# A hybrid decoder layer on eight cores: the sample's rows moved from fifth to third of five blocks

**Profile.** One profiled execution on the slowest core, in us unless ns is written; L12 is line 12 of the kernel. 1 busy time (PEld: TensorE's weight loads), 2 busy tenths in 40 slices (PEclk: granted clock), 3 DMA queues, 4 the chain that ended last, 5 costly groups with the idle time before them and its releaser, 6 DMA issues.

```text
span 1946.1 us, 33545 instructions; the slowest of 8 cores (1919.6 to 1946.1 us)
## 1 busy us (share of the span) xinstructions
PE 1493.1 (77%) x13424; PEld 729.0 (37%) x13424; DVE 849.2 (44%) x1517; ACT 770.0 (40%) x1368; POOL 98.1 (5%) x136
## 2 busy tenths in 40 slices
PE   3655557778889979897899797878996775789945
PEld 1312453333345424333454243334542323444432
DVE  1427233236844442568344426573434265343231
ACT  3524333455633334655333436643432424401221
POOL 0230001000000010000000000000001011000000
PEclk9676556989899989898999798989997867889956
DMA  9999936995212144322132433212212765123397
GB/s 204 167 128 191 107 43 130 157 175 134 87 67 110 67 163 140 119 91 83 53 123 96 160 105 128 92 66 88 93 73 102 245 186 154 45 55 122 121 291 244
DMA packets 88837, 243.52 MB, mean 125 GB/s; under 512 B 29680, under 2 KB 56688, under 8 KB 72560
## 3 DMA queue, kind: packets, MB, share of 16 engines
q0 software_dynamic: 63056, 71.80, 23.0%
q1 hardware_dynamic: 21024, 138.12, 21.1%
q10 hardware_dynamic: 4608, 31.46, 4.7%
HBM read 252.65 MB, written 48.44 MB: 155 GB/s over the span
## 4 chain that ended last, share of the span: by engine, by line
PE 54%; DVE 15%; ACT 11%; DMA 10%; issue 9%; POOL 1%; ACTq 0%; SPq 0%; DVEq 0%; POOLq 0%
PE ps L1026 12%; PE ps L1014 10%; PE ps L982 6%; PE ps L590 4%; DMA sb_yring<-wbf 3%; PE ps L993 3%; PE ps L703 2%; DMA sb_xring<-wbfx 2%; DMA wbf<-w_b_out 2%; DMA sb_xring<-w_in 1%; PE ps L791 1%; PE ps L867 1%; PE ps L779 1%; DVE sb_arx L1525 1%; PE ps L785 1%
## 5 line engine op out<-in xcount | busy, mean ns | idle before, releaser
L1014 PE MATMUL ps<-sb_hT,sb_yring 128*128 128x512 bf16 (+1 forms) x1280 | 265.5, 361 | 19.1 <-ACT sb_hT L1324 7.3
L1026 PE MATMUL ps<-sb_yring,sb_ary 128*128 128x512 bf16 (+1 forms) x1088 | 263.4, 391 | 6.3 <-DMA sb_yring<-wbf 6.1
L1651 DVE TENSOR_TENSOR sb_ary<-sb_ary 128x512 bf16<-128x512 f32 (+1 forms) x160 | 95.3, 597 | 205.1 <-ACT sb_ary L1331 204.0
L1331 ACT ACTIVATE sb_ary<-ps 128x512 f32<-128x512 f32 (+1 forms) x160 | 83.2, 522 | 239.4 <-PE ps L1014 225.7
L982 PE MATMUL ps<-sb_hT,sb_yring 128*128 128x512 bf16 (+1 forms) x640 | 154.7, 395 | 22.9 <-DMA sb_yring<-wbf 12.5
L703 PE MATMUL ps<-sb_hT,sb_xring 128*128 128x512 bf16 (+1 forms) x560 | 129.2, 387 | 50.1 <-DMA sb_xring<-w_in 20.5
L1014 PEld LDWEIGHTS ps<-sb_hT,sb_yring 128*128 128x128 bf16 x1280 | 106.4, 104 | 140.2 <-issue 47.8
L1026 PEld LDWEIGHTS ps<-sb_yring,sb_ary 128*128 128x128 bf16 (+1 forms) x1088 | 102.4, 101 | 130.1 <-issue 26.6
L1626 DVE SCALAR_TENSOR_TENSOR sb_ary<-sb_ary,ps 128x512 f32<-128x512 f32 (+1 forms) x80 | 47.5, 594 | 228.1 <-PE ps L982 172.0
L1658 DVE TENSOR_TENSOR sb_ary<-sb_ary,ps 128x512 f32<-128x512 f32 (+1 forms) x68 | 46.8, 688 | 150.6 <-PE ps L1026 150.6
L590 PE MATMUL ps<-sb_hT,sb_xring 128*128 128x512 bf16 (+1 forms) x480 | 95.8, 358 | 20.8 <-DMA sb_xring<-wbfx 14.1
(11 more groups left out here) (272 smaller groups left out, 2312.1 us busy)
## 6 DMA issues: line engine op xcount, KB each, us to landing
sb_yring<-wbf SPq DMA_DIRECT2D x90, 1024.0 KB, 6.0
sb_yring<-wbf SPq DMA_DIRECT2D x40, 768.0 KB, 6.2
sb_xring<-wbfx ACTq DMA_DIRECT2D x28, 1024.0 KB, 5.1
wbf<-w_up POOLq DMA_DIRECT2D x8, 1024.0 KB, 23.7
wbf<-w_down POOLq DMA_DIRECT2D x8, 1024.0 KB, 26.0
sb_ary<-xp POOLq DMA_DIRECT2D x16, 512.0 KB, 8.1
y_p<-sb_ary POOLq DMA_DIRECT2D x16, 512.0 KB, 4.4
sb_xring<-w_in POOLq DMA_DIRECT2D x7, 1024.0 KB, 18.3
```

The source lines that it names most:

```text
L1014: m = e.matmul(p, wu[:, k, (fb % 4) * 128:(fb % 4 + 1) * 128], h[:, k, 0:n], start=k == 0, stop=k == 7)
L1026: m = e.matmul(p, Y.aT[:, k, i * 128:i * 128 + r], wd[k // 8][:, k % 8, :], start=k == 0, stop=k == 15)
L1331: e.activation(Y.rl[s % 2][:, 0:n], pst[next(bank)][:, 0:n], AF.Relu)._wait_ge(*on("up_mm", b, s)).then_inc(*inc("rl", b, s))
L1651: e.tensor_tensor(Y.aT[:, s % 16, 0:n], rl, rl, ALU.mult)._wait_ge(*on("rl", b, s)).then_inc(*inc("aT", b, s))
```

**Starting point.**

| | before |
|---|---|
| median of 3 runs | 1963.38 us (1952.08 to 1989.85) |
| profiled execution | 1947.67 us, span of its slowest core 1946.1 us |
| TensorE matmul busy | 1493.1 us (77%) |
| VectorE / ScalarE busy | 849.2 us (44%) / 770.0 us (40%) |
| HBM | 252.65 MB read, 48.44 MB written |
| chain that ended last | PE 54%, DVE 15%, ACT 11%, DMA 10%, issue 9% |

**Computes.**

```python
h = rmsnorm(x) ; u = h @ W_in          # 2048 HGRN2 + 1792 RWKV-7 + 2048 gate columns
o_a, s_a = hgrn2(u_a, s_a)             # 4 heads, state 128x128, chunks of 64 rows, state carried
o_b, s_b = rwkv7(u_b, u_b_prev, s_b)   # 8 heads, state 64x64, token shift, state carried
x = x + (sig(u_ga) * (o_a @ W_a) + sig(u_gb) * (o_b @ W_b)) @ W_out
x = x + relu(rmsnorm(x) @ W_up)**2 @ W_down     # 1024 -> 4096 -> 1024
y = rmsnorm(x)                         # also returned: both states and the last normalised row
```

**Modification.** The order of blocks becomes prompt 0, prompt 1, sample, prompt 2, prompt 3. A prompt block's chunk numbers now come from a field `c0` instead of its position. The branch of prompt 2 is issued beside the sample's dense part, with a share of 0.5 where every other period has 0.65; the dense part of the last prompt block is issued alone at the end. The states that a prompt block hands on skip the sample's block, and the loads of the block behind the sample wait until the sample's RWKV states are stored.

```diff
-SAMPLE = 4
+SAMPLE, LAST = 2, 4
...
-Group = collections.namedtuple("Group", "id n tiles rows csz nch nci nlev is_s")
-GR = [Group(b, 512, [4 * b + i for i in range(4)], 128, 64, 8, 2, 5, False) for b in range(4)] + [Group(4, 64, [16], 64, 4, 16, 1, 1, True)]
+Group = collections.namedtuple("Group", "id n tiles rows csz nch nci nlev c0 is_s")
+GR = [Group(b + b // SAMPLE, 512, [4 * b + i for i in range(4)], 128, 64, 8, 2, 5, 8 * b, False) for b in range(4)]
+GR.insert(SAMPLE, Group(SAMPLE, 64, [16], 64, 4, 16, 1, 1, None, True))
...
-def run_period(branch, dense):
+def run_period(branch, dense, share):
...
-        credit += (room or 1.0) * DENSE_PER_PART
+        credit += (room or 1.0) * share
...
-DENSE_PER_PART = 0.65
+
+PROMPT_SHARE, SAMPLE_SHARE = 0.65, 0.5
...
         def after_rwkv(e, g):
             e.wait_ge(*on("oTb", g.id, 3))
-            if g.id == 3:
-                e.wait_ge(*on("o_wkp"))
+            if g.is_s:
+                for q in range(4):
+                    e.wait_ge(*on(f"o_wks{q}"))
...
         def pool_norm_in(e, g):
-            e.wait_ge(*on("chain_pe.y", 8 * g.id - 1))
+            if g.id - 1 == SAMPLE:
+                after_rwkv(e, GR[SAMPLE])
+            else:
+                e.wait_ge(*on("chain_pe.y", GR[g.id - 1].c0 + 7))
...
-                run_period(pe_branch(e, GR[b]) if b < NBLK else (), pe_dense(e, GR[b - 1]) if b else iter(()))
+                run_period(pe_branch(e, GR[b]) if b < NBLK else (), pe_dense(e, GR[b - 1]) if b else iter(()), SAMPLE_SHARE if b - 1 == SAMPLE else PROMPT_SHARE)
```

More of the change, by code:

```diff
@@ L281, in hgrn_buffers @@
             return B
-        HB = [hgrn_buffers(512, False)] * 4 + [hgrn_buffers(64, True)]
+        HB = [hgrn_buffers(512, False)] * 4
+        HB.insert(SAMPLE, hgrn_buffers(64, True))
         def rwkv_buffers(n, is_s):
@@ L325, in rwkv_buffers @@
             return B
-        RB = [rwkv_buffers(512, False)] * 4 + [rwkv_buffers(64, True)]
+        RB = [rwkv_buffers(512, False)] * 4
+        RB.insert(SAMPLE, rwkv_buffers(64, True))
         Y = SimpleBuffers()
@@ L350, in after_norm @@
             e.wait_ge(*on("hT", g.id, len(g.tiles) - 1))
-            if g.id == 3:
+            if g.id == LAST:
                 e.wait_ge(*on("o_shp"))
@@ L452, in pool @@
                         pool_res_in(e, GR[b - 1])
-                    if b == 3:
+                    if b == LAST:
                         e.wait_ge(*on("hf", 15))
@@ L475, in pool @@
                         e.wait_ge(*on("wkp_sb"))
-                        e.dma_start(out=wk_p.rearrange("h i k -> i h k"), in_=RB[0].ysq[0][0:64, :].rearrange("p (h k) -> p h k", h=8)).then_inc(*land("o_wkp"))
+                        e.dma_start(out=wk_p.rearrange("h i k -> i h k"), in_=RB[LAST].ysq[0][0:64, :].rearrange("p (h k) -> p h k", h=8)).then_inc(*land("o_wkp"))
                     if g.is_s:
                         pool_rwkv_states(e)
-                    else:
+                    if b != LAST:
                         pool_norm_in(e, GR[b + 1])
@@ L524, in pool_y_out @@
                 e.dma_start(out=dst, in_=Y.xres[0:g.rows, i, :]).then_inc(*land(f"o_y{i}", g.id))
-            if g.is_s:
-                e.wait_ge(*on("o_y0", g.id))
+            if g.id == LAST:
+                for i in range(len(g.tiles)):
+                    e.wait_ge(*on(f"o_y{i}", g.id))
         def pool_hgrn_states(e):
@@ L624, in pe_hgrn @@
                         if i:
-                            e.wait_ge(*on("hs_dve.St", 8 * b + 2 * i - 2 + ci))
+                            e.wait_ge(*on("hs_dve.St", g.c0 + 2 * i - 2 + ci))
                         for j in range(4):
                             m = e.matmul(ps[:, j, :], B.kt_tm[i][rs, j * 128:(j + 1) * 128], B.v_tm[i][rs, j * 128:(j + 1) * 128], start=True, stop=True)
-                        m.then_inc(*inc("su_mm", 8 * b + 2 * i + ci))
+                        m.then_inc(*inc("su_mm", g.c0 + 2 * i + ci))
                 yield
@@ L639, in pe_hgrn @@
                     for ci in range(2):
-                        c = 8 * b + 2 * i + ci
+                        c = g.c0 + 2 * i + ci
                         if c:
@@ L675, in pe_hgrn @@
             if not g.is_s:
-                e.wait_ge(*on("hs_dve.St", 8 * b + 7))
+                e.wait_ge(*on("hs_dve.St", g.c0 + 7))
             else:
@@ L805, in pe_chain @@
             for ci in range(2):
-                n = 8 * b + 2 * i + ci
+                n = g.c0 + 2 * i + ci
                 rs = (lo64, hi64)[ci]
@@ L850, in pe_post @@
             else:
-                e.wait_ge(*on("chain_dve.H", 8 * b + 7))
+                e.wait_ge(*on("chain_dve.H", g.c0 + 7))
             for q in range(4):
@@ L949, in pe_branch @@
             yield from pe_post(e, g)
-            if g.id == 3:
-                e.wait_ge(*on("oTb", 3, 3))
+            if g.id == LAST:
+                e.wait_ge(*on("oTb", LAST, 3))
                 for j in range(4):
@@ L1120, in act_hgrn @@
                     for ci in range(2):
-                        c = 8 * b + 2 * i + ci
+                        c = g.c0 + 2 * i + ci
                         if c:
-                            e.wait_ge(*(on("po_half", b, i) if ci else on("po_mm", b, i - 1) if i else on("po_mm", b - 1, 3)))
+                            e.wait_ge(*(on("po_half", b, i) if ci else on("po_mm", b, i - 1) if i else on("po_mm", b - (2 if b - 1 == SAMPLE else 1), 3)))
                         e.copy(Shb[(c + 1) % 2][:], Sh[:])._wait_ge(*on("Sh", c)).then_inc(*inc("Shb", c))
@@ L1154, in mix @@
                 if not g.is_s:
-                    e.activation(carry[(b + 1) % 2][:, jb:jb + 1], pa[:, n - 1:n], AF.Identity, bias=0.0, scale=mu)
+                    e.activation(carry[(g.c0 // 8 + 1) % 2][:, jb:jb + 1], pa[:, n - 1:n], AF.Identity, bias=0.0, scale=mu)
                 e.activation(B.mixed(jb)[:, 0:n], pa[:, 0:n], AF.Identity, bias=0.0, scale=omu).then_inc(*inc("mix_act.A", b, jb))
@@ L1295, in act_branch @@
             yield from act_post(e, g)
-            if g.id == 3:
-                e.copy(RB[3].ysq[0][0:64, :], pst[0][0:64, :])._wait_ge(*on("wkp_tr")).then_inc(*inc("wkp_sb"))
+            if g.id == LAST:
+                e.copy(RB[LAST].ysq[0][0:64, :], pst[0][0:64, :])._wait_ge(*on("wkp_tr")).then_inc(*inc("wkp_sb"))
                 yield
@@ L1349, in act @@
             for b in range(NBLK + 1):
-                run_period(act_branch(e, GR[b]) if b < NBLK else (), act_dense(e, GR[b - 1]) if b else iter(()))
+                run_period(act_branch(e, GR[b]) if b < NBLK else (), act_dense(e, GR[b - 1]) if b else iter(()), SAMPLE_SHARE if b - 1 == SAMPLE else PROMPT_SHARE)
         def dve_norm(e, g):
@@ L1404, in dve_hgrn @@
                     for ci in range(2):
-                        state(8 * b + 2 * i + ci, i * 128 + ci * 64 + 63)
+                        state(g.c0 + 2 * i + ci, i * 128 + ci * 64 + 63)
                         yield
@@ L1456, in mix @@
                 else:
-                    e.tensor_tensor(out[:, 0:1], A[:, 0:1], carry[b % 2][:, jb:jb + 1], ALU.add)
+                    e.tensor_tensor(out[:, 0:1], A[:, 0:1], carry[g.c0 // 8 % 2][:, jb:jb + 1], ALU.add)
                     e.scalar_tensor_tensor(out[:, 1:n], pa[:, 0:n - 1], mu, A[:, 1:n], ALU.mult, ALU.add).then_inc(*inc("mix.xm", b, jb))
@@ L1682, in dve @@
             for b in range(NBLK + 1):
-                run_period(dve_branch(e, GR[b]) if b < NBLK else (), dve_dense(e, GR[b - 1]) if b else iter(()))
+                run_period(dve_branch(e, GR[b]) if b < NBLK else (), dve_dense(e, GR[b - 1]) if b else iter(()), SAMPLE_SHARE if b - 1 == SAMPLE else PROMPT_SHARE)
         block = st.enter_context(nc.Block())
```

**Predicted.** TensorE was taken to set the pace mid-kernel, weight pieces the lone sample end. Lone prompt end 195 plus mixed period 290 minus 475 gave +10 us on a median of 1963: forecast 1972 us, range 1935 to 2003.

**Outcome.** Run time went up by 1.4%.

| | before | after |
|---|---|---|
| median of 3 runs | 1963.38 us | 1982.58 us (1977.86 to 1983.61) |
| profiled execution | 1947.67 us | 1983.61 us |
| span of its slowest core | 1946.1 us | 1982.0 us |
| TensorE matmul busy | 1493.1 us (77%) | 1491.1 us (75%) |

The ratio is 1.0139, 95% interval [1.0112, 1.0167]: slower by about 27 us, and inside 2%. The two profiled executions differ by 36 us. TensorE's busy time is the same to 2 us; its idle time is not.

The account below looks back on a forecast made before the run.

Parts of the forecast that it names:

- the forecast's sum: Last periods: lone prompt end 195 plus mixed period 290, less the 475 us they replace, gives +10 us.
- the mixed period: Period with a prompt branch beside the sample's dense stages, put at 290 us.
- 120 us for what comes ahead of the branch's tile stage: Start of the mixed period: norm, projections and keys with a little dense work, about 120 us.
- 154 us for the tile stage and all behind it: Mixed period: tiles, chains and post work alone, 154 us as in the first period, TensorE at clock 0.50.
- 15 us of sample work: Mixed period: sample work counted within the part ahead of the tiles, chains and post work, 15 us.
- The lone prompt end: Kernel's end, a prompt block's dense stages alone: 166 us of products, 195 us with norm gap, low clock, final norm and store.
- about 45 us of sample products: Mixed period: sample products added if TensorE stayed the limit, about 45 us.
- dependent waits at the half clock: Mixed period: dependency waits at the half clock pay back the freed end; the sum is +10 us.
- The other side: Sample's products and spread weight loads fit the branch's idle gaps, keeping the clock up: mixed period 250 us, kernel about 1933 us.
- 258 us: Mixed period if TensorE stayed the limit everywhere: 379 less 166 plus about 45 us; the forecast said it won't.

**Why the prediction was right, and which term was off.**

**The outcome is an exchange of two dense parts between a filled and an empty place.** The forecast was no change beyond 2%, with a likeliest time 9 us above the median; the kernel became 1.39% slower, about 27 us. The mechanism was the forecast one: the end becomes longer by the products of a whole prompt block, and the period that loses them does not shrink by as much. The size was short: the forecast's sum gave +10 us where the exchange cost +36, because the period in which a prompt branch runs beside the sample's dense part was put at 290 us and took 311. That the forecast of 1972 us came within 11 us of the measured median has some luck in it: the sum was added to a median of 1963 us, 16 us above the execution from which its rows were read (1947.67 us).

With the sample's dense part left out of the changed kernel, a prompt branch alone took 272 us. That prices all four pairings, by the lengths of the periods:

| dense part of | beside a prompt branch | alone at the end | moved by the change |
|---|---|---|---|
| the sample | 311 - 272 = 39 us | 97 us | -58 us |
| a prompt block | 377 - 272 = 105 us | 199 us | +94 us |

The sum is +36 us. The profiled spans differ by 1982.0 - 1946.1 = 35.9 us; that the two agree so closely is in part chance, for the sample branch's period also became some 4 us shorter, and by the ratio of all executions the change cost about 27 us. The sample's weight-bound end did go: 58 of its 97 us were saved. But a prompt block's dense part is the better filler, and it was taken out of the gaps of a branch.

**Where the 94 us come from.** A prompt branch alone has TensorE busy for 185 of 272 us at a clock of 0.65; a prompt dense part alone has 173 of 199 us at 0.93. Paired, in the kernel before, they had it busy for 326 of 379 us at 0.93. So pairing saves 185 + 173 - 326 = 32 us of busy time, with the branch's products at the higher clock, and 87 + 26 - 53 = 60 us of idle time, which the one fills for the other (92 us together; this pair took 379 us, the pair in the table 377). The change gives this up once, at the end, and gets too little back in the mixed period.

**The lone prompt end, forecast at 195 us, took 199.** 768 products at 0.216 us are 166 us; the rest is the norm, the start and the last norm with its store. The Trainium skill, in "TensorE: Matmul & The Clock Gate", section "Wait — 56ns, not 53.3ns?", gives 215.7 ns for 512 columns at 2.4 GHz. The trace agrees: a run of 128 products in the kernel before took 27.63 us, 0.216 us each, at a granted clock of 1.00.

**The mixed period, forecast at 290 us, took 311. This is the term that was mis-sized.** It was put together as 120 us for what comes ahead of the branch's tile stage (norm, projections, keys), 154 us for the tile stage and all behind it, and 15 us of sample work. The windows split at the first tile product show both parts with a prompt block's dense part beside the branch (kernel before), with the sample's (kernel after), and with none (sample's dense part left out). Columns: us; busy time of PE, PEld, DVE, ACT, POOL; granted clock; DMA share; GB/s.

```profile
728.40:912.50 184.10, 157.94 (x764) 67.92 (x765) 100.96 (x164) 106.44 (x173) 0.18 (x1) 0.92 0.31 111
912.50:1107.00 194.50, 167.86 (x2200) 83.75 (x2201) 84.75 (x148) 66.70 (x124) 6.17 (x12) 0.94 0.28 99
```

```profile
1096.00:1258.00 162.00, 106.20 (x686) 52.09 (x695) 86.07 (x161) 92.24 (x169) 2.67 (x5) 0.78 0.41 138
1258.00:1406.00 148.00, 112.21 (x2007) 75.47 (x2006) 60.27 (x130) 53.35 (x117) 4.83 (x9) 0.66 0.37 131
```

```profile
1081.00:1221.00 140.00, 93.83 (x422) 39.70 (x423) 77.76 (x127) 76.80 (x133) 2.14 (x4) 0.75 0.23 83
1221.00:1353.00 132.00, 90.93 (x1744) 64.49 (x1742) 51.82 (x100) 47.51 (x87) 4.18 (x8) 0.54 0.09 34
```

So the first part took 162 us, 42 more than the 120, and the second 148, less than its 154. The forecast named no row for its 120 us, and the kernel before had one: the same part took 184 us there, with a prompt block's dense part mixed in. Even with no dense work at all it lasted 140 us, with TensorE busy for 94 of them, VectorE for 78 and ScalarE for 77. No engine fills it, and TensorE's longest waits there are for VectorE, up to 9 us each: the steps of the three engines wait for one another. The 154 us came from the kernel's first period; alone in this place the same stage took 132 us, and why the first period's is longer was not looked into.

**The sample's own 39 us were forecast mostly as an overlap, and weren't one.** Of about 45 us of sample products the forecast let 15 lengthen the period. Measured against the branch alone, TensorE was busy for 34 us more and idle for 93 us instead of 87: there were gaps, but they did not shrink. By the busy times the 39 us are 53 us of sample products, less 19 us by which the branch's own products were shorter (clock 0.72 instead of 0.65), and 5 us more of idle time. This is bookkeeping, and what the hand-overs between engines cost by themselves is not shown. With only a quarter of the sample's products left the period still took 300 us, but the clock fell back to 0.65; TensorE waited for 12 us for ScalarE's tanh of the sample, but in part in place of other waits. How finely the sample's steps are dealt out made no difference between the two settings tried: with the share at 0.65 instead of 0.5 the period took 310 to 315 us.

**The forecast laid the loss to dependent waits at the half clock; both are there, and the waits are the larger.** With the branch alone TensorE is idle for 87 us. The clock's part is an estimate from three runs: the branch's own products were busy for 185 us at a clock of 0.65, for 166 us at 0.72 and for 145 us at 0.91, so against 0.91 the low clock costs the branch alone some 40 us. A higher clock bought by added work didn't pay: with the sample's products made 512 columns wide the clock was 0.91, and the period took 333 us instead of 311. Of 76 us of added products, the gaps took 34, the faster clock gave back 20, and 22 lengthened the period.

**The other side** that the forecast named was a mixed period of 250 us, if the sample's products and loads fit into the gaps and kept the clock up. It didn't come about: the branch alone took 272 us at a clock of 0.65, and with the clock at 0.91 the period took 333. The loads did fit: on the profiled core no wait of TensorE in the mixed period was for a weight piece. The sample's products didn't.

**What to carry to other kernels.**

Before moving a small block away from a lone place, price both blocks in both places: what counts is not that the lone place is half idle, but which work fills a neighbour's gaps best. A floor for the mixed period comes from running the branch with nothing beside it, at the clock it then has; subtracting TensorE work from the paired period gave 258 us here, less than the 272 us of the branch alone, for it leaves out the waits between dependent steps and the lower clock (0.65 alone, 0.93 paired).

**What the runs showed that was not expected.**

In the tile stage of the mixed period TensorE was busy for 32.7 of 50 us, in short groups between waits, and the granted clock was 0.55 of full speed, mostly its lower level of 1.2 GHz; in the lone end it was busy for 49.8 of 50 us at 1.00, the level of 2.4 GHz. Of 76 us of products added to the mixed period 20 us were given back by the clock, which rose from 0.72 to 0.91. And the 26 weight pieces of the sample's dense part, which made TensorE wait 16 times for 27.7 us in all at the end of the kernel before, did not hold it up once in the mixed period on the profiled core, at a DMA share of 0.39 instead of 0.83.
